# Half-width TensorE products in turns: attention values of two heads, state space outputs of two groups, each pair on the two halves of the array's columns

**Profile.** The page is one execution under the profiler, slowest core; times in us unless marked ns, Lnnn a source line. Parts: engine busy times, 40 slices in busy tenths (PEclk is TensorE's granted clock), DMA queues, the critical chain, the costliest instruction groups (busy, mean ns, idle before and its releaser), DMA issues. The chain is left out here.

```text
span 4061.1 us, 44371 instructions
## 1 busy us (share of the span) xinstructions
PE 3769.1 (93%) x16819; PEld 2901.1 (71%) x16819; DVE 2069.4 (51%) x2631; ACT 1079.2 (27%) x1480; POOL 1070.7 (26%) x835
## 2 busy tenths in 40 slices
PE   7889999968999979999898999997899999789999
PEld 6657888746788858887566888762578877357887
DVE  4446555774554475445345545565443346544334
ACT  3442122112222122222333212333222223332221
POOL 0443624600363426350342635001200000130000
PEclk9999999978999989999889999987999999889999
DMA  3105444122444324442112444210133321013332
GB/s 102 52 21 125 128 125 114 54 59 58 114 132 132 107 75 129 135 118 84 52 32 72 139 122 125 87 34 21 42 93 94 91 81 55 21 32 83 88 104 78
DMA packets 554319, 346.08 MB, mean 85 GB/s; under 512 B 33270, under 2 KB 535420, under 8 KB 554172
## 3 DMA queue, kind: packets, MB, share of 16 engines
q1 hardware_dynamic: 540348, 293.79, 25.9%
q0 software_dynamic: 13824, 50.34, 4.3%
HBM read 341.01 MB, written 3.08 MB: 85 GB/s over the span
## 5 line engine op out<-in xcount | busy, mean ns | idle before, releaser
L1271 PE MATMUL ps<-h_hi,w_hi 128*128 128x512 f32 x2880 | 1142.0, 397 | 36.4 <-DVE h_lo L1192 12.3
L1272 PE MATMUL ps<-h_lo,w_hi 128*128 128x512 f32 x2880 | 1126.1, 391 | 0.0
L1273 PE MATMUL ps<-h_hi,w_lo 128*128 128x512 f32 x2880 | 1125.7, 391 | 0.0
L1233 DVE TENSOR_TENSOR w_lo<-w,w_hi 128x2048 fp32r<-128x2048 f32 (+2 forms) x294 | 663.6, 2258 | 168.3 <-ACT w_hi L1226 166.2
L1226 ACT ACTIVATE w_hi<-w 128x2048 fp32r<-128x2048 f32 (+2 forms) x294 | 507.2, 1726 | 707.8 <-PE ps L1273 633.9
L1271 PEld LDWEIGHTS ps<-h_hi,w_hi 128*128 128x128 f32 x2880 | 543.8, 189 | 156.4 <-issue 37.4
L1273 PEld LDWEIGHTS ps<-h_hi,w_lo 128*128 128x128 f32 x2880 | 543.4, 189 | 115.1
L1272 PEld LDWEIGHTS ps<-h_lo,w_hi 128*128 128x128 f32 x2880 | 544.1, 189 | 108.3 <-issue 0.5
L1362 DVE TENSOR_TENSOR sg<-sg,ps 128x512 f32<-128x512 f32 x132 | 90.8, 688 | 719.3 <-ACT sg L1347 719.3
L1271 PE MATMUL ps<-a_hi,w_hi 128*128 128x512 f32 x1056 | 411.9, 390 | 0.0
L1273 PE MATMUL ps<-a_hi,w_lo 128*128 128x512 f32 x1056 | 411.0, 389 | 0.0
(11 more groups left out here) (471 smaller groups left out, 4132.1 us busy)
## 6 DMA issues: line engine op xcount, KB each, us to landing
w<-in_ffn_w_gate_up SPq DMA_DIRECT2D x176, 512.0 KB
w<-in_w_ada POOLq DMA_DIRECT2D x96, 512.0 KB, 6.9
w<-in_ffn_w_down SPq DMA_DIRECT2D x64, 704.0 KB
w<-in_w_gate_up SPq DMA_DIRECT2D x88, 512.0 KB
w<-in_w_down SPq DMA_DIRECT2D x32, 704.0 KB
w<-in_fox_w_in SPq DMA_DIRECT2D x32, 512.0 KB
w<-in_w_in SPq DMA_DIRECT2D x14, 1024.0 KB
w<-in_fox_w_in SPq DMA_DIRECT2D x8, 1024.0 KB
```

Of the source, the lines that this page charges most:

```text
L1233: last = nc.vector.tensor_tensor(lo, raw, hi.bitcast(F32), ALU.subtract)
L1271: nc.tensor.matmul(out, hi, a[0][:, k, :], start=k == 0, stop=False)
L1272: nc.tensor.matmul(out, hi, a[1][:, k, :], start=False, stop=False)
L1273: return nc.tensor.matmul(out, lo, a[0][:, k, :], start=False, stop=k == kt - 1)
```

**Old kernel.**

- time, median of 3 runs: 4062.7 us (4062.31 to 4064.3)
- the profiled execution: 4062.85 us, span 4061.1 us
- PE busy: 3769.1 us, 93% of the span
- DVE busy: 2069.4 us, 51%
- ACT busy: 1079.2 us, 27%
- POOL busy: 1070.7 us, 26%
- granted clock of TensorE, mean: 0.953

**Computes.**

```python
# forgetting attention, 16 heads of 64, layers 0 and 3 (the causal attention of 8 heads ends in the same product)
def one_block(args):
    q_b, c_b, start = args
    logits = jnp.einsum('bhqd,bhkd->bhqk', q_b, k) * scale
    logits = logits + c_b[..., :, None] - c[..., None, :]
    q_pos = start + jnp.arange(Q_BLOCK, dtype=jnp.int32)
    mask = key_pos[None, :] <= q_pos[:, None]
    p = jax.nn.softmax(jnp.where(mask, logits, -jnp.inf), axis=-1)
    return jnp.einsum('bhqk,bhkd->bhqd', p, v)

# S5: 64 groups of 16 channels, 64 complex states each, layer 1
bu = jnp.einsum('gpc,bsgc->bsgp', b_bar, u_g)
_, states = lax.associative_scan(combine, (lam_seq, bu), axis=1)
y = jnp.einsum('gcp,bsgp->bsgc', c_mat, states).real.reshape(B, S, D_MODEL)
y = y + d.astype(F32) * u
```

**Patch.**

`times_v` takes a pair of heads instead of one: for each block of keys it gives the product of the even head (columns 0 to 63 of the array, PSUM partitions 0 to 63) and then that of the odd one (columns 64 to 127). It is called in odd iterations only, once both heads' probabilities are turned. In `outputs` of the S5 layer odd groups move to PSUM partitions 64 to 127, and the three products of two groups alternate; ScalarE evicts odd groups from those partitions.

```diff
 def outputs(q):
-            for g in range(8):
-                r, h = g // 2, 64 * (g % 2)
-                out = ps[0:S5_CH, 2 + g % 2, r * P:(r + 1) * P]
-                mm(out, self.ug[:, 8 * q + g], self.taps[q % 3][:, g], start=True, stop=False)
+            for r in range(4):
+                out = [ps[64 * i:64 * i + S5_CH, 2 + i, r * P:(r + 1) * P] for i in range(2)]
+                for i in range(2):
+                    mm(out[i], self.ug[:, 8 * q + 2 * r + i], self.taps[q % 3][:, 2 * r + i], start=True, stop=False)
                 for a in range(2):
-                    last = mm(out, self.st[q % 2][a][h:h + 64, r], self.v0[q][a][h:h + 64, 144 * r + 16:144 * r + 144], start=False, stop=a == 1)
+                    for i in range(2):
+                        h = slice(64 * i, 64 * i + 64)
+                        last = mm(out[i], self.st[q % 2][a][h, r], self.v0[q][a][h, 144 * r + 16:144 * r + 144], start=False, stop=a == 1)
...
-                last = act(self.y[q % 2].rearrange("p j (r g c) -> p g r j c", g=2, c=C5)[:, a], ps[0:S5_CH, 2 + a, :].rearrange("p (g j c) -> p g j c", g=4, c=C5), ACT.Copy)
+                last = act(self.y[q % 2].rearrange("p j (r g c) -> p g r j c", g=2, c=C5)[:, a], ps[64 * a:64 * a + S5_CH, 2 + a, :].rearrange("p (g j c) -> p g j c", g=4, c=C5), ACT.Copy)
...
-    def times_v(self, e, s):
+    def times_v(self, e, p):
         m, nc = self.m, self.m.nc
-        e.wait_ge(m.sem["pt_ready"], m.at("pt_ready", 3 * (s + 1)))
-        if s % 2 == 0 and s:
-            e.wait_ge(m.sem["o_taken"], m.at("o_taken", s // 2))
-        h = 64 * (s % 2)
+        e.wait_ge(m.sem["pt_ready"], m.at("pt_ready", 3 * (2 * p + 2)))
+        if p:
+            e.wait_ge(m.sem["o_taken"], m.at("o_taken", p))
         for b in range(ST):
             part, at = self.PT_AT[b]
-            last = nc.tensor.matmul(m.ps[h:h + 64, 7, b * P:S], self.v(b, s), self.pt[s % 2][part][:, at:at + (ST - b) * P], start=b == 0, stop=b == ST - 1)
-        last.then_inc(m.sem["pv_done"], 1)
+            for i in range(2):
+                last = nc.tensor.matmul(m.ps[64 * i:64 * i + 64, 7, b * P:S], self.v(b, 2 * p + i), self.pt[i][part][:, at:at + (ST - b) * P],
+                                        start=b == 0, stop=b == ST - 1, skip_group_check=True)
+        last.then_inc(m.sem["pv_done"], 2)
...
-            if s >= 2:
-                self.times_v(e, s - 2)
+            if not even and s >= 3:
+                self.times_v(e, s // 2 - 1)
...
-        self.times_v(e, self.heads - 2)
-        self.times_v(e, self.heads - 1)
+        self.times_v(e, self.heads // 2 - 1)
```

**After the run.** Run time stayed within half a per cent, down by 0.43%.

| | before | after |
|---|---|---|
| median of 10 runs | 4062.5 us (4053.4 to 4067.8) | 4043.6 us (4037.0 to 4050.2) |
| ratio, 95% interval | | 0.9957 (0.9946 to 0.9967) |
| the profiled execution | 4062.85 us | 4043.6 us |

A forecast was written before the change was run, and what follows sets the result against it. TensorE, busy 93% of the span, was taken to bound both places. Savings of 27 us (forgetting attention), 9 us (other attention) and 8 us (S5) sum to 44 us, so 4062.7 us becomes 4019 us, range 3998 to 4042 us.

The forecast's parts named there:

- Half-width products on different halves overlap fully: Attention value products: a pair of heads falls from 4.6 to about 2.4 us, removing 2.2 us for each of 24 pairs.
- 1.7 of the 2.2 us for each of 16 pairs reach the end, 27 us: Forgetting attention: projections fill the gaps, so 1.7 us of each pair's 2.2 us saving shortens the kernel, 27 us in all.
- clock term for S5: S5 steps 1 to 4: longer idle time before VectorE's weights can cost clock, counted as +4 us.
- way to the other side: Rival: long two-half streams do not overlap and even heads idle 0.5 us each, 12 us, giving 4075 us; chance of slower 0.03.
- 1.1 us for each of 8 pairs in the latent attention, 9 us: Other attention: nothing else covers even heads' wait for the exponential, so only 1.1 us a pair is gained, 9 us.
- S5 gives 8 us: 12 us from the first and the last three steps, less 4 us in steps 1 to 4: S5 outputs: a step's outputs fall from 7.5 to about 4 us; TensorE-bound steps gain 12, waiting steps lose 4, net 8.

**Why the prediction was wrong.**

**The main cause of the measured outcome.** The change makes the kernel 19 us faster (ratio 0.9957, 0.9946 to 0.9967), through two kinds of stage: the S5 outputs, 105.6 to 95.1 us, and the two latent attentions (the causal ones of 8 heads), 70.9 to 64.3 us each. The two forgetting attentions, where most of the gain was expected, gained next to nothing (209.0 to 208.2 and 209.7 to 206.3 us), though 19 to 20 us of TensorE's work, counted at full clock, went from each. In the first, 7.1 us came back as idle time and 11.7 us because TensorE ran 56.4 us of its busy time at the half clock (1.2 instead of 2.4 GHz), up from 33.1. The idle time of the even heads, whose value product now runs with that of the odd head, caused the loss of clock: with dummy products in it (small bf16 products whose results are not used), and the overlap left as it is, the half-clock time fell to 13.4 us, the stage to 194.2 us and the kernel to 4018.6 us (0.9895 of before, 0.9878 to 0.9911). Each part alone: with only the S5 outputs changed the kernel took 4047.7 us (0.9970, 0.9956 to 0.9984), with only the attention changed 4055.2 us (0.9982, 0.9966 to 0.9999).

**"Half-width products on different halves overlap fully": right.** It was read from products of the kernel before, 33 ns a record with 32 columns and 31 ns with 64. The pair of heads takes 2.31 us, one head took 2.30, and the two start 0.01 us apart. The Trainium skill, "TensorEngine Tiling (Array Packing)", section Key Properties, says that different tiles can run weight loads and products in parallel; the trace agrees. The order matters: with all four products of one head before those of the other a pair took 3.85 us.

**"1.7 of the 2.2 us for each of 16 pairs reach the end, 27 us": wrong, the step that failed.** The two forgetting attentions, which hold these pairs, gave 0.8 and 3.4 us. The step treated the product of the even head as work only. It was also what kept TensorE busy between waits. Two things took its place:
- A wait. The projection after the third logits needs PSUM banks 0 and 1 back from VectorE's staging of the odd head. Before, the value product of 2.3 us covered that wait in 12 of 14 pairs; after, it shows in all 14, with 1.05 us on average. Pairs that ran wholly at full clock show what is left: from one pair to the next 25.0 us in the kernel before and 24.1 us in the changed kernel with filled waits, so 0.9 us and not 1.7.
- The clock. An even head after has up to four waits (1.17, 0.89, 0.66 and 1.38 us in one) with 0.5 to 1 us of work between them; behind them the products take 0.63 us each instead of 0.39. Every pair but the first of each stage had 5.6 to 6.2 us of its busy time at the half clock and was 25.4 to 26.8 us from the next; before, it was 0 to 6.3 us, and 25.0 to 27.5 us. The prediction had a clock term for S5 and none here, although the first forgetting attention already ran 33.1 of its 182.1 us of busy time at the half clock before the change.

The idle time of the bare even heads stood in the prediction only on its way to the other side, as 0.5 us each and without its effect on the clock. It grew by 7.1 and 7.9 us, 0.9 to 1.0 us for each of 8 pairs.

**Idle time or the overlap itself: which costs the clock.** Two halves at once might load the array more and so cost clock as well. But the clock rose, 0.84 to 0.96, when work was added and the overlap kept; and it stayed at 0.84 when most of the overlap was taken away and the even heads left bare. That kernel, with all four products of one head before those of the other, took 4069.9 us, more than before (1.0022, 1.0011 to 1.0033). The Trainium skill, "TensorE: Matmul & The Clock Gate", section HAM oscillation, describes products that start cold again after each wait of a loop, a long wait for a transfer in its case. The trace agrees in kind but not in the wait: here several short ones did it, and no single wait in a middle pair was above 1.4 us.

**"1.1 us for each of 8 pairs in the latent attention, 9 us": right in kind, too small.** Stages of 70.9 us fell to 64.3 us, 13 us for both. The forecast had the next logits wait for the exponential once the value product was gone. They don't: that wait is 0.87 us before and after, the idle time of such a stage rose only from 14.0 to 15.6 us, and the time at the half clock from 13.0 to 14.7 us.

**"S5 gives 8 us: 12 us from the first and the last three steps, less 4 us in steps 1 to 4": right in its mechanism, a little small.** The stage gave 10.5 us. In a middle step the saving became wait, 2.07 to 6.29 us before the turned weights, and these then ran at the half clock (1.97 us for 1.10). That step grew from 13.85 to 14.94 us, and the four together by 3.6 us, close to the forecast 4 us; the first step and the last three gave 14.1 us. With 16 dummy products in each of these waits the step shown was 13.45 us and the stage 90.6 us.

**The sum.** By stages: 44 us forecast, less 23 us in the forgetting attentions, plus 4 us in the latent ones and 2.5 us in S5, is about the 28 us that these stages gave.

**What stays open.** The changed stages of the two profiles give 27.8 us together, the profiled executions 19.3 us. The other stages were 8.4 us longer in the profile after (6.3 us of it in the stretch behind the second forgetting attention, 666.6 to 672.9 us, with 47.3 us at the half clock for 35.6). Their code is the same. With the attention part alone that stretch also took 672.9 us, with the same 47.3 us at the half clock; in three other kernels with changed attention it took 669.1 to 669.7 us, and in two with the attention of before 667.3 and 668.1 us. Whether the change shifts their clock, or it is the spread of executions (13 us over 10 runs), was not settled.

**What to carry to other kernels.**

Work that is off an engine's longest chain can still be what keeps TensorE's clock up. Before taking products out of a stretch with many short waits, add up the idle time that will stand there together, and look at whether products behind such waits already run at the half clock; if so, price the loss, or keep something in the gap. When a saving is given back, split the stage into work, idle time and half-clock time before looking for a contention: that split named the cause here.

**What the runs showed of the hardware that was not expected.**

- Waits of at most 1.4 us each, up to 4.1 us in an even head, were enough to bring the half clock, which lay on 56.4 of 174.2 us of busy time in the first forgetting attention. 18 small bf16 products for each even head brought that to 13.4 us: the stage became 14 us shorter with about 16 us more work in it.
- Filling the waits pays in the kernel before too (4050.3 us, 0.9974), but together with the change it gives more than the sum: 41.7 us against 18.9 + 8.8 us (from the medians: 4060.3 - 4018.6; 4062.5 - 4043.6; 4059.1 - 4050.3). Part of that may be that the changed kernel had 18 dummy products for each even head and this one 10; no run here parts the two.
- Two halves of the array's columns overlap in part even when one half's four products all come before the other's: 3.85 us for 4.60 us of products.
